# A two-layer hybrid trunk on eight cores: the order of work in the sample MLP, the S5 setup, the first step and the sample states is changed

### Which function is being tuned?

```python
def _s5(u, s_re0, s_im0, lam_re, lam_im, log_dt, b_re, b_im, c_re, c_im, d_skip, glu_w, glu_b):
    dt = jnp.exp(log_dt.astype(F32))[:, None]
    mag = jnp.exp(lam_re * dt)
    ang = lam_im * dt
    ab_re, ab_im = mag * jnp.cos(ang), mag * jnp.sin(ang)
...
    _, _, s_re, s_im = lax.associative_scan(combine, (a_re, a_im, bu_re, bu_im), axis=1)
    y = (jnp.einsum('blgp,ghp->blgh', s_re, c_re.astype(F32))
         - jnp.einsum('blgp,ghp->blgh', s_im, c_im.astype(F32))
         + d_skip.astype(F32) * ug)
    y = jax.nn.gelu(y.reshape(bsz, l, S5_WIDTH))
    out = y * jax.nn.sigmoid(y @ glu_w.astype(F32) + glu_b.astype(F32))
    return out, s_re[:, -1], s_im[:, -1]
...
def _ab_mixer(h, pos, s_re0, s_im0, ret0, w_in, lam_re, lam_im, log_dt, b_re, b_im, c_re, c_im,
              d_skip, glu_w, glu_b, w_out):
    z = (h @ w_in).astype(F32)
...
    y_s5, s_re, s_im = _s5(u, s_re0, s_im0, lam_re, lam_im, log_dt, b_re, b_im, c_re, c_im,
                           d_skip, glu_w, glu_b)
    q = _rotary(q.reshape(bsz, l, RET_HEADS, RET_DK), pos)
    k = _rotary(k.reshape(bsz, l, RET_HEADS, RET_DK), pos) * (RET_DK ** -0.5)
    v = v.reshape(bsz, l, RET_HEADS, RET_DV)
    o, ret_new = _retention(q, k, v, ret0)
    o = o * lax.rsqrt(jnp.mean(o * o, axis=-1, keepdims=True) + NORM_EPS)
    y_ret = jax.nn.silu(g) * o.reshape(bsz, l, RET_WIDTH)
    y = jnp.concatenate([y_s5, y_ret], axis=-1).astype(h.dtype) @ w_out
    return y, s_re, s_im, ret_new
...
def _conv_ffn(h, buf, w_gate, w_up, conv_w, conv_b, w_down):
    l = h.shape[1]
    gpre = h @ w_gate
    ext = jnp.concatenate([buf.astype(gpre.dtype), gpre], axis=1)
    conv = conv_b + conv_w[0] * ext[:, 0:l]
    for j in range(1, CONV_W):
        conv = conv + conv_w[j] * ext[:, j:j + l]
    y = (jax.nn.silu(conv) * (h @ w_up)) @ w_down
    return y, ext[:, l:]
...
def _trunk(x, pos, s5_re, s5_im, ret, hg, conv, p):
    for layer in range(DEPTH):
        h = _rmsnorm(x, p['norm_mix'][layer])
...
        x = x + y.astype(x.dtype)
        h = _rmsnorm(x, p['norm_ffn'][layer])
        y, buf = _conv_ffn(h, conv[layer], p['ffn_w_gate'][layer], p['ffn_w_up'][layer],
                           p['ffn_conv_w'][layer], p['ffn_conv_b'][layer], p['ffn_w_down'][layer])
        x = x + y.astype(x.dtype)
```

### What does the change do?

Five things are done. (1) In the sample segment's MLP, ScalarE's gate copies and linear step of unit f+1 stand ahead of the SiLU of unit f instead of behind it; VectorE's order stays. (2) The chunk tables are no longer made by five doubling steps from the squared rotation: the angle of eight steps is folded into plus or minus pi, multiplied by 0 to 63 (a new small load), folded again, and ScalarE takes two sines of 1024 elements per partition. (3) In segment 0 the first two S5 scans (`sv`, `sb`) come ahead of the tables `YE` and `T`, and sine and cosine of the next segment's rotary angles are made behind the sum of squares of its input instead of ahead of the squares. (4) The sample states of S5 and retention are asked for at `last`, ahead of the store of the second half of y; the S5 outputs and the round trip of the samples' y move to state units 7 and 11. (5) The four mixer loads that were issued together behind the last v and g matmuls are issued one by one at four points of the order.

```diff
@@ -259,8 +259,8 @@
     def step(t):
         return [("sv", t), ("sb", t)]
 
-    p = [("col0",), ("vg", 0), ("sc", 0), ("ye", 0), ("ye", 1), ("tab",), ("vg", 1), ("o", 0), ("kv", 0), ("sc", 1), ("yt", 0)]
-    p += step(0) + [("ytr", 0), ("vg", 2)] + step(1) + [("o", 1), ("kv", 1)] + step(2) + [("yt", 1), ("vg", 3)] + step(3) + [("sc", 2)]
+    p = [("col0",), ("vg", 0), ("sc", 0)] + step(0) + [("ye", 0), ("vg", 1), ("o", 0), ("kv", 0), ("sc", 1), ("yt", 0)] + step(1) + [("ye", 1), ("ytr", 0)]
+    p += [("tab",), ("vg", 2), ("o", 1), ("kv", 1)] + step(2) + [("yt", 1), ("vg", 3)] + step(3) + [("sc", 2)]
     p += [("sy", 0), ("sy", 1), ("ytr", 1), ("sy", 2), ("last",), ("sy", 3), ("o", 2), ("kv", 2), ("sc", 3), ("yt", 2), ("ytr", 2)]
     return p + [("o", 3), ("kv", 3), ("yt", 3), ("ytr", 3), ("wait",), ("glu", 0)]
 
@@ -338,8 +338,6 @@
                 nxt = MIXERS[n + 1]
                 at = [x for x, _ in main].index(m(("kv", 1, HC - 1) if stage == "c" else ("glu", 0)))
                 main[at:at] = [(("M", *nxt, ("xsq", k)), 0) for k in range(KT)]
-            if stage == "ab" and s in (0, 2):
-                main += [(("M", "ab", s + 1, (kind,)), 0) for kind in ("rope", "sincos")]
             tail = [m(("out", mo)) for mo in range(KT)]
             end = [m(("oss",))]
         else:
@@ -362,6 +360,8 @@
             if n + 1 < len(MIXERS) and MIXERS[n + 1][0] == "ab":
                 after = [("M", *MIXERS[n + 1], ("xss",))]
                 beside = [x for k in range(KT) for x in (beside[k], ("M", *MIXERS[n + 1], ("h", k)))]
+        if n < len(MIXERS) and MIXERS[n] in (("ab", 0), ("ab", 2)):
+            after = after + [("M", "ab", MIXERS[n][1] + 1, (kind,)) for kind in ("rope", "sincos")]
         if n == 0:
             order += pre + [x for x, _ in main] + after
         elif n == 8:
@@ -702,15 +702,13 @@
         root_act(K, ("oss", ("ab", "c")[l], s), s, F.rs1, "o_ss", "o_rs")
     if kind == "ss":
         root_act(K, ("fss", s, l), s, F.rs0, "f_ss", "f_rs")
-    if kind == "G" and (s != SMP or a[0] % FH == 0):
+    if kind == "G":
         gate_act(K, s, l, *a)
     if kind == "U":
         f, = a
         cb = F.cb[f % 2]
         K.act.wait_ge(S["f_conv"], s, l, f, end)
         nc.scalar.activation(out=cb[:, 0:width(s)], in_=cb[:, 0:width(s)], func=AF.Silu).then_inc(S["f_silu"](s, l, f), 1)
-        if s == SMP and (f + 1) % FH != 0:
-            gate_act(K, s, l, f + 1)
     if kind == "D" and a[0] == 1:
         half, mo = a
         if mo == 0:
@@ -936,15 +934,6 @@
     def tt(out, a, b, op, *key):
         do(v.tensor_tensor(out=out, in0=a, in1=b, op=op), *key)
 
-    p_re, p_im = L.cosA, L.sinA
-    for i in range(3):
-        q_re, q_im = L.sq8[i]
-        tt(L.t1, p_re, p_re, M)
-        tt(L.t2, p_im, p_im, M)
-        tt(q_re, L.t1, L.t2, B)
-        tt(L.t1, p_re, p_im, M)
-        do(v.tensor_scalar(out=q_im, in0=L.t1, scalar1=2.0, scalar2=None, op0=M), "sq8", i)
-        p_re, p_im = q_re, q_im
     do(v.tensor_scalar(out=L.nr, in0=ab_re, scalar1=-1.0, scalar2=None, op0=A))
     tt(L.t1, lre, lre, M)
     tt(L.t2, lim, lim, M)
@@ -975,44 +964,24 @@
     v.tensor_copy(out=K.mag8, in_=L.mag8).then_inc(S["s_keep"](4), 1)
 
 
-CE_LEVELS = 5
-
-
-def s5_ce_dve(K, level):
+def s5_ce_dve(K):
 
     L, S = K.L, K.S
     v, V = K.nc.vector, K.dve
-    M, A, B = ALU.mult, ALU.add, ALU.subtract
-    n = 2 << level
-
-    def do(ins, *key):
-        chained(V, S["v_s5"], ins, "cE", *key)
-
-    def tt(out, a, b, op, *key):
-        do(v.tensor_tensor(out=out, in0=a, in1=b, op=op), *key)
-
-    p_re, p_im = L.sq8[2] if level == 0 else L.pq[level - 1]
-    q_re, q_im = L.pq[level]
-    if level == 0:
-        do(v.memset(L.cE[:, :, 0:1], 1.0), "one")
-        do(v.memset(L.sE[:, :, 0:1], 0.0), "zero")
-        do(v.tensor_copy(out=L.cE[:, :, 1:2], in_=p_re.unsqueeze(2)), "c1")
-        do(v.tensor_copy(out=L.sE[:, :, 1:2], in_=p_im.unsqueeze(2)), "s1")
-    tt(L.pt[0], p_re, p_re, M, n, 0)
-    tt(L.pt[1], p_im, p_im, M, n, 1)
-    tt(q_re, L.pt[0], L.pt[1], B, n, 2)
-    tt(L.pt[0], p_re, p_im, M, n, 3)
-    do(v.tensor_scalar(out=q_im, in0=L.pt[0], scalar1=2.0, scalar2=None, op0=M), n, 4)
-    qr = q_re.unsqueeze(2).broadcast_to([128, 16, n])
-    qi = q_im.unsqueeze(2).broadcast_to([128, 16, n])
-    ce, se = L.cE[:, :, 0:n], L.sE[:, :, 0:n]
-    u = [x[:, :, 0:n] for x in L.u2]
-    tt(u[0], ce, qr, M, n, 5)
-    tt(u[1], se, qi, M, n, 6)
-    tt(L.cE[:, :, n:2 * n], u[0], u[1], B, n, 7)
-    tt(u[0], ce, qi, M, n, 8)
-    tt(u[1], se, qr, M, n, 9)
-    tt(L.sE[:, :, n:2 * n], u[0], u[1], A, n)
+    chained(V, S["v_s5"], v.tensor_scalar(out=L.ang, in0=L.r, scalar1=8.0, scalar2=None, op0=ALU.mult), "cE", "eight")
+    range_reduce(K, L.r8, L.ang, L.tmp2, ("eight",))
+    V.wait_ge(K.D["chunk_in"])
+    chained(V, S["v_s5"], v.tensor_tensor(out=L.sE, in0=L.r8.unsqueeze(2).broadcast_to([128, 16, NCH]),
+                                          in1=L.chunk.unsqueeze(1).broadcast_to([128, 16, NCH]), op=ALU.mult), "cE", "angle")
+    range_reduce(K, flat(L.sE), flat(L.sE), flat(L.cE), ("ce",))
+    fold_cos(K, flat(L.cE), flat(L.sE), ("ce",))
+
+
+def s5_ce_act(K):
+    L, S = K.L, K.S
+    K.act.wait_ge(S["v_trig"], "ce", "fold")
+    K.nc.scalar.activation(out=flat(L.sE), in_=flat(L.sE), func=AF.Sin).then_inc(S["cos"]("sin", "ce"), 1)
+    K.nc.scalar.activation(out=flat(L.cE), in_=flat(L.cE), func=AF.Sin).then_inc(S["cos"]("ce"), 1)
 
 
 def s5_x_dve(K, i):
@@ -1239,6 +1208,10 @@
         rows = slice(16 * (3 - t), 16 * (4 - t))
         nc.sync.dma_start(out=K.ys_d[t].rearrange("g c f n -> c g (f n)"), in_=L.yGs[rows].rearrange("p (g f) n -> p g (f n)", f=4)).then_inc(
             K.D["ysw_out"](t), 16)
+
+
+def unshuffled_s_sp(K):
+    nc, L = K.nc, K.L
     K.sp.wait_ge(K.D["ysw_out"], 3)
     nc.sync.dma_start(out=L.ygs.rearrange("p t f n -> p t (f n)"), in_=K.ys_d.rearrange("t g c f n -> (g c) t (f n)")).then_inc(K.D["y_in1"](), 16)
 
@@ -1278,6 +1251,8 @@
     V.wait_ge(S["s_v"], s, ft)
     if ft == 0 and s == 2:
         V.wait_ge(K.D["dg_in"], 1, S5_IN_TABLES[-1])
+    if ft == 0 and s == 0:
+        V.wait_ge(S["cos"], "ce")
     if ft > 0:
         V.wait_ge(S["s_scan"], s, ft - 1, 1)
     tt(L.tq[0], bre, ce, M, 0)
@@ -1878,7 +1853,7 @@
     q.wait_ge(K.S["s_xtr"], "k", 3, 1)
     q.wait_ge(K.S["p_s5"], "pd")
     q.wait_ge(K.S["v_s5"], "YE", 1, 1)
-    q.wait_ge(K.S["v_s5"], "cE", NCH // 2)
+    q.wait_ge(K.S["v_s5"], "cE", "angle")
     q.wait_ge(K.S["v_s5"], "X", 1)
     q.wait_ge(K.S["s_keep"], 4)
     q.wait_ge(K.D["t_in"], 0, 7)
@@ -1993,6 +1968,8 @@
             K.nc.scalar.copy(out=L.psw[64:128, 0:n], in_=b[0:64, 0:n]).then_inc(S["a_sw2"](s, j, ci), 1)
         if s == 0 and j in (4, 7):
             s5_it_act(K, j // 7)
+        if s == 0 and j == 7:
+            s5_ce_act(K)
     if kind == "tab":
         s5_k_act(K)
     if kind == "vg":
@@ -2063,17 +2040,14 @@
             v.tensor_tensor(out=(L.qT if which == "q" else L.kT)[:, h, c0:c0 + n], in0=ta, in1=psw, op=ALU.add).then_inc(S["a_rot"](s, j, ci), 1)
         if s == 0 and j < 6:
             s5_x_dve(K, j)
-        elif s == 0:
-            s5_ce_dve(K, 2 * (j - 6))
-            s5_ce_dve(K, 2 * (j - 6) + 1)
+        if s == 0 and j == 7:
+            s5_ce_dve(K)
     if kind == "col0":
         if s == 0:
             K.dve.wait_ge(K.D["dg_in"])
         s5_col0_dve(K, s)
     if kind == "sc":
         ret_sc_dve(K, s, *a)
-        if s == 0 and a[0] == 0:
-            s5_ce_dve(K, 4)
     if kind == "kv":
         ret_kv_dve(K, s, *a)
     if kind == "yt":
@@ -2105,6 +2079,13 @@
         out_dve(K, "ab", s, *a)
 
 
+def freed(s, kind, *a):
+
+    at = {SMP: [("vg", NT), ("sy", 2), ("sy", 3), ("ru", 4)], 0: [("vg", 3), ("sv", 3), ("sy", 1), ("sy", 3)]}.get(
+        s, [("vg", 3), ("sc", 3), ("sy", 2), ("sy", 3)])
+    return at.index((kind, *a)) if (kind, *a) in at else None
+
+
 def ab_pool(K, s, kind, *a):
     S = K.S
     end = last(s)
@@ -2116,9 +2097,9 @@
         m_next_pool(K, ("ab", s, 2 + a[0] // 2), "a_ps", s, a[0] + 4, end)
     if s == 0 and kind == "enter":
         s5_setup_pool(K)
-    if kind == "vg" and a[0] == ret_tiles(s)[-1][0]:
-        for i in range(4):
-            m_next_pool(K, ("ab", s, 6 + i), "r_vg", s, a[0], i // 2)
+    i = freed(s, kind, *a)
+    if i is not None:
+        m_next_pool(K, ("ab", s, 6 + i), "r_vg", s, ret_tiles(s)[-1][0], i // 2)
     if kind == "sb":
         s5_out_pool(K, s, *a)
     if kind == "ru":
@@ -2175,19 +2156,21 @@
         nc.sync.dma_start(out=K.s5_p, in_=K.s5carry.rearrange("p a b -> p (a b)")).then_inc(K.D["out_s5p"](), 16)
         K.sp.wait_ge(S["r_state"], s, NT - 1)
         nc.sync.dma_start(out=K.ret_p.rearrange("h p d -> p h d"), in_=K.Sret).then_inc(K.D["out_ret_p"](), 16)
-    if kind == "s5s":
+    if kind == "last" and s == SMP:
         s5s_sp(K)
         for i in range(R_SLOTS):
             rets_load_sp(K, i)
-    if kind == "s5y":
```

(14 more changed lines are left out.)

### What does the profiler show before the change?

One profiled execution on the slowest core, in us unless ns is written; L12 is line 12 of the kernel. 1 busy time (PEld: TensorE's weight loads), 2 busy tenths in 40 slices (PEclk: granted clock), 3 DMA queues, 4 the chain that ended last, 5 costly groups with the idle time before them and its releaser, 6 DMA issues.

```text
span 2377.8 us, 35098 instructions; the slowest of 8 cores (2358.3 to 2377.8 us)
## 1 busy us (share of the span) xinstructions
PE 1858.1 (78%) x10596; PEld 938.6 (39%) x10596; DVE 1329.7 (56%) x3180; ACT 964.0 (41%) x1877; POOL 465.2 (20%) x709
## 2 busy tenths in 40 slices
PE   4256777578887987867877878887798889888997
PEld 1133333234554644322354555333333334333343
DVE  7855555445554653455474464664646565556554
ACT  3144343135454544322344354433443545354422
POOL 2030022211221120232200211012212221222110
PEclk9667898789998998888898877998999999999999
DMA  7238547667663765486796646777676767786596
GB/s 152 56 56 175 92 74 118 150 135 119 109 119 63 117 107 86 80 201 154 142 169 157 96 82 135 133 138 124 104 133 115 128 104 125 116 124 104 119 145 121
DMA packets 161318, 283.83 MB, mean 119 GB/s; under 512 B 44000, under 2 KB 99424, under 8 KB 159584
## 3 DMA queue, kind: packets, MB, share of 16 engines
q0 software_dynamic: 59328, 211.84, 55.8%
q1 hardware_dynamic: 101808, 69.74, 10.4%
HBM read 461.04 MB, written 31.72 MB: 207 GB/s over the span
## 4 chain that ended last, share of the span: by engine, by line
PE 47%; DVE 19%; ACT 13%; issue 12%; DMA 5%; POOL 1%; DVEq 1%; SPq 1%; ACTq 0%; POOLq 0%
PE ps L642 15%; PE ps L655 11%; PE ps L2332 7%; PE ps L1853 4%; ACT arena L694 2%; PE ps L1523 2%; PE ps L2344 2%; DVE arena L797 2%; DMA ret_s<-arena 1%; DMA arena<-wgu 1%; PE ps L1907 1%; DVE arena L749 1%; ACT L711 1%; DVE arena L1276 1%; DVE arena L612 1%
## 5 line engine op out<-in xcount | busy, mean ns | idle before, releaser
L642 PE MATMUL ps<-arena 128*128 128x512 bf16 (+1 forms) x3520 | 756.6, 369 | 125.3 <-ACT arena L694 75.3
L642 PEld LDWEIGHTS ps<-arena 128*128 128x128 bf16 x3520 | 350.3, 104 | 450.9 <-issue 210.3
L655 PE MATMUL ps<-arena 128*128 128x512 bf16 (+1 forms) x1760 | 351.1, 357 | 23.5 <-DVE arena L749 15.6
L694 ACT ACTIVATE arena<-ps,consts_sb 128x512 f32<-128x512 f32 (+1 forms) x220 | 156.7, 712 | 442.0 <-PE ps L642 309.7
L749 DVE TENSOR_TENSOR arena<-arena,ps 128x512 bf16<-128x512 f32 (+1 forms) x220 | 129.2, 591 | 211.8 <-ACT arena L711 106.7
L655 PEld LDWEIGHTS ps<-arena 128*128 128x128 bf16 x1760 | 174.2, 102 | 174.8 <-issue 43.3
L2332 PE MATMUL ps<-arena 128*128 128x512 bf16 (+1 forms) x960 | 199.4, 360 | 49.3 <-DVE arena L2425 16.4
L565 POOL DMA_DIRECT2D arena<-wgu x176 | 96.8, 552 | 622.8 <-PE ps L642 410.5
L760 DVE TENSOR_TENSOR x<-x,ps 128x512 f32<-128x512 f32 (+1 forms) x160 | 93.7, 592 | 172.0 <-PE ps L655 171.8
L797 DVE SCALAR_TENSOR_TENSOR arena<-ps,consts_sb,arena 128x511 f32<-128x511 f32 x132 | 98.6, 747 | 157.7 <-ACT arena L694 157.4
L2332 PEld LDWEIGHTS ps<-arena 128*128 128x128 bf16 x960 | 94.8, 102 | 143.2 <-issue 71.7
(11 more groups left out here) (252 smaller groups left out, 2491.0 us busy)
## 6 DMA issues: line engine op xcount, KB each, us to landing
arena<-wgu POOLq DMA_DIRECT2D x176, 512.0 KB, 6.3
arena<-wd POOLq DMA_DIRECT2D x80, 512.0 KB, 6.1
arena<-wc POOLq DMA_DIRECT2D x64, 512.0 KB, 6.4
arena<-wab POOLq DMA_DIRECT2D x40, 512.0 KB, 7.9
arena<-wo POOLq DMA_DIRECT2D x32, 512.0 KB, 8.0
x<-xp SPq DMA_DIRECT2D x8, 1024.0 KB, 10.8
arena<-hg SPq DMA_DIRECT2D x32, 256.0 KB, 5.7
hg_s<-arena SPq DMA_DIRECT2D x32, 256.0 KB, 4.9
```

Of the source, the lines that this page charges most:

```text
L642: ins = mm(bank(K, use)[:, 0:n], lhsT=w[:, 0 if kind == "G" else 1, k, :], rhs=F.hF[:, k, c0:c0 + n], start=k == 0, stop=k == KT - 1)
L655: ins = mm(bank(K, use)[:, 0:n], lhsT=w, rhs=F.actT[:, j, c0:c0 + n], start=j == 0, stop=j == FH - 1)
L694: nc.scalar.activation(out=cb[:, c0:c0 + n], in_=b[:, 0:n], func=AF.Identity, bias=K.consts[:, cbo + f:cbo + f + 1], scale=K.consts[:, cw2 ...
```

### What were the times without the change?

| | |
|---|---|
| median of 3 runs | 2375.0 us (2374.9 to 2384.71) |
| profiled execution, its own time | 2379.37 us |
| its span on the slowest core (core 0) | 2377.8 us; the 8 cores 2358.3 to 2377.8 us |
| busy of core 0 | PE 1858.1, DVE 1329.7, ACT 964.0, POOL 465.2 us |
| mean granted TensorE clock, core 0 | 0.893 of full speed |
| chain that ended last | PE 47%, DVE 19%, ACT 13%, issue 12%, DMA 5% |

### What did the forecast say?

No engine alone was taken to pace the kernel: TensorE, busy 1858 of 2378 us, otherwise waits for chains of short steps. Terms 20 + 7 + 15 + 25 = 67 us, counted as 50, gave 2325 us, 8 in 10 between 2290 and 2357.

### What happened to the run time?

Change in run time: -3.4%.

| | before | after |
|---|---|---|
| median of all runs (4 each, with one of before beside the new ones) | 2374.95 us | 2296.45 us |
| undisturbed runs | 2369.3 to 2384.7 us | 2294.7, 2296.1 and 2296.8 us |
| slowest core's span, profiled | 2377.8 us | 2295.3 us |
| mean granted clock, core 0 | 0.893 | 0.913 |

The ratio is 0.9663 (95% interval 0.9623 to 0.9703): 78 us less.

The account below looks back on a forecast made before the run.

Parts of the forecast that it names:

- gate copies: Sample segment's MLP: copies of unit f+1 under the taps of unit f shorten TensorE's 75.3 us wait; 25 us gained.
- rotary sines: Ahead of the squares, for which TensorE waits up to 11.8 us: sine and cosine go behind the sums; 7 us, both places.
- The strongest way to the other side: In-order ScalarE: waiting copies hold back the previous unit's SiLU some 2 us in 44 units; first scan waits for new sines.
- The 2400 us given for this way: Whole kernel time if held-back SiLUs and the first scan's wait for new sines prevail; slower was given 0.04.
- The deduction of 17 us: Whole kernel: of 67 us summed only 50 counted, as mixer and MLP share TensorE in program order and waits return.
- the other terms of the sum, 42 us: Terms beside the gate copies: first step 20 us, rope ahead of the squares 7, sample states and single loads 15.
- The first stage, counted at 20 us: Setup: doubling removed, YE and table behind the first two scans; 20 us of TensorE's 28.4 us YE wait gained.
- States and loads, counted at 15 us: Sample-state and gate-load chain: states issued ahead of y's round trip gain 10 us, mixer loads issued singly 5.

### Why the direction was right and the size was not

The prediction was 2325 us, 50 less than 2375; the measured time is 2296.5 us, 78 less. The main cause is the order of ScalarE's work in the sample segment's MLP: with the gate copies of the next unit ahead of the SiLU as the only change, the kernel took 2326.8 us, 48 us less. Next come the chunk tables, the early scans and the rotary sines: with these three undone together the changed kernel took 2319.4 us, 23 us more than 2296.1. The remaining 7 us fall to the sample states and the loads; with the states alone asked for behind y again it took 2304.0, 8 more.

**The gate copies, counted at 25 us: the mechanism was right, the size was half.** TensorE's wait for ScalarE's linear step of the gate fell from 75.3 to 11.0 us (10.2 with this part alone), because copies and taps now run side by side; from one SiLU to the next it is 4.3 us instead of 5.6 in a pair of units with little mixer work between them. Of this, 31 us came back as waits for the product of the SiLU (14.0 before, 45.2 after, with the part alone), which leaves 34 us of idle time. What the sum did not have at all is the clock: TensorE idles less in the two stages with sample units and was granted more. In the stage of mixer ab of segment 2 the median of the eight cores was 0.905 before and 0.925 after, and the same matmuls took 227 and 219 us; with only this part undone it was 0.905 again and 228 us. On core 0, with 0.83 before and 0.92 after, they took 244 and 219. Over all stages the part alone took 16 us of busy time away beside the 34 of idle. The Trainium skill, page "PSUM — Partial Sum Buffer", section "Engine vs sequencer instructions", says that the queues of ScalarE and VectorE are strictly first in, first out; the trace agrees, as the next SiLU starts right behind the last linear step ahead of it (690.16 us, after 689.68), although its own taps had ended at 689.55.

**The strongest way to the other side, the SiLU held back by the copies by some 2 us in each of 44 units, did not outweigh the gain.** In the unit just named it is 0.6 us. The wait for the product grew by 31 us, of which holding may be a part; how large a part was not measured. But 65 us of the wait for the gate went. The 2400 us given for this way do not come out of its own numbers: 44 times 2 us are 88, and the other terms of the sum, 42 us, would have been taken off.

**The deduction of 17 us for waits that come back was wrong as it stood.** It was taken off the whole. New waits did come, 6 to 14 us for y on its way back through DRAM in the stage of mixer ab of segment 2 and 6 to 8 us for output weights in the first output projection, but the higher clock gave more: over all stages TensorE's idle time fell by 57 us and its busy time by 25.

**The first stage, counted at 20 us for its tables and order and at 7 for the rotary sines: the sum was about right, the reasons were half right.** The stage went from 213.1 to 187.9 us. The 20 us were to come out of TensorE's wait of 28.4 us for the YE products; that wait is 13.6 us now, 15 less, and was 18.3 with the old order put back. The new order, with YE and the table behind the first scans, gives 2.8 us of the stage. The folded angles give 9.7: from the last rotation to the first YE product VectorE took 16 us before, and part of the doubling stood ahead of that rotation; the short fold and the nine passes over 1024 elements took 10.9 us, the nine passes alone 9.2, estimated at 10. The sines behind the squares give 10.3 us in the first stage and 5.7 in that of mixer ab of segment 2, and 8.9 of it come back in the stage between, that of the sample segment's mixer ab. Undone singly the order, the tables and the sines change the kernel's time by -1, 4 and 2 us, but undone together by 23: the first stage is then 24 us longer, the sample segment's 6 shorter, and those of mixer ab of segment 2 and of mixer c of segment 1 are 7 and 4 longer. For the sines the trace shows why the next stage gives back: the last output weights are queued behind five MLP loads and land 29 us after their issue, and a first stage that ends 10 us sooner waits 8 us for them. For the other two I can't say what takes up the difference; the sample segment's stage has 3 us of it with the doubling put back, and the old order put back lengthens it by 2 us. That a term is free when undone alone does not show that it is worth nothing.

**States and loads, counted at 15 us: they gave about 7, as the rest of 78 less 48 and 23.** Each changes how long the other's transfers take. Asking for the states ahead of y takes 9 us from TensorE's wait for them (29.2 to 20.6 us, medians of the eight cores). The single loads remove the wait for gate weights (8 to 12 us before, none after, 4 to 10 with the four loads together), but two of them go out 3 us ahead of the states, and the wait for states is 20.6 us with them and 9.7 with the four loads together. In the stage of mixer ab of segment 2, the single loads go with the wait of 6 to 14 us for y, which is 0 to 6 us with the loads together, and that stage is 7 us longer for it. Whether the loads should be single can't be settled here: with them together the kernel took 2293.7 and 2309.3 us. In the sample segment's stage idle time was then 10 us less, but seven of the eight cores were granted a clock of 0.79 to 0.84 there, against 0.84 to 0.88 with single loads.

**What stays open.** The stage of mixer c of segment 1, which no part touches, went from 369.0 to 361.9 us, all in busy time (289.9 to 283.0). It was 366.1 with the gate copies as the only change and 366.1 with the three parts of the first stage undone, and 359 to 362 in every run that undid one part. It goes with the clock granted there (median 0.879 to 0.880 in the kernel before and in the two runs of 366.1 us, 0.900 to 0.905 in the others); why the clock differs was not found.

### What carries over to other kernels?

Where several engines hand a unit round in a ring, look for what one engine does for the next unit that stands behind its last step for this one, and count the idle time from the whole ring: the wait moves to the next engine, and only the difference is gained. Where the granted clock of a stage is below full, a removed wait can be worth more than its length, since the matmuls beside it may also get faster: here 34 us of idle time went with 16 us of busy time. Before a stage is made shorter, see whether a transfer behind other transfers will be waited for at its new end; and judge parts that shorten one stage by undoing them together as well as singly.

### What did the runs show of the hardware that I had not expected?

GpSimd and VectorE slow each other when both work from on-chip memory. With YE's products beside the scans' products, the former took 1518 ns instead of 1357 (f32 result) and 1693 instead of 1358 (bf16), and GpSimd's products of 256 elements 1278 and 1252 instead of 746 and 724. These means mix instructions that met with others that did not: beside YE's products, at 95 to 104 us on core 0, GpSimd's took 1.65 to 1.91 us each, and 0.72 when VectorE's were over. All twelve products of YE took VectorE 2.6 us more and all twenty-four of the scans took GpSimd 10 us more, in the stage where the new order was to save time. The Trainium skill, page "SBUF — State Buffer", section "Who interferes with whom", says that a VectorE instruction with two inputs in SBUF contends with a GpSimd instruction that reads SBUF; both kinds here are such, and the traces agree.

The first four loads of sample states, of 256 KB each, took SyncE 6.6 to 16.4 us to issue over the eight cores (14.8 on core 0), where three weight loads had gone out up to 4 us ahead on core 0. They took 3.2 to 8.9 us in the kernel before, and 2.3 to 3.5 us with the four mixer loads together. The store of y stands behind them and went out later as well: at 403.3 us on core 0, 15 us after the first of them was issued.
